# Projection stage: weights in four half blocks instead of three, first block's weights on ScalarE's queue, two input tiles issued first

**Profile.** The page is one execution under the profiler, slowest core; times in us unless marked ns, Lnnn a source line. Parts: engine busy times, 40 slices in busy tenths (PEclk is TensorE's granted clock), DMA queues, the critical chain, the costliest instruction groups (busy, mean ns, idle before and its releaser), DMA issues. The chain is left out here.

```text
span 1922.4 us, 23560 instructions
## 1 busy us (share of the span) xinstructions
PE 1704.8 (89%) x9059; PEld 817.5 (43%) x9059; DVE 520.7 (27%) x1164; ACT 471.2 (25%) x1095; POOL 164.7 (9%) x164
## 2 busy tenths in 40 slices
PE   6988989799997589999769999983999998999994
PEld 3434564456654235555434555541333332333331
DVE  2101110577775123333302333331211111111110
ACT  2244300354442135454400010110111111111110
POOL 0000000222223000000000000001011110111100
PEclk9999999899999689999869999995999999999997
DMA  4141020200003811110055222126899999999984
GB/s 133 46 142 33 7 92 0 98 31 33 33 17 117 278 49 54 38 44 28 33 197 203 88 77 88 55 97 260 324 383 405 403 405 391 393 404 389 397 314 121
DMA packets 80188, 321.98 MB, mean 167 GB/s; under 512 B 16184, under 2 KB 39904, under 8 KB 66416
## 3 DMA queue, kind: packets, MB, share of 16 engines
q1 hardware_dynamic: 64848, 276.54, 37.2%
q0 software_dynamic: 9792, 31.25, 5.9%
q10 hardware_dynamic: 5456, 12.90, 1.8%
HBM read 284.30 MB, written 46.86 MB: 172 GB/s over the span
## 5 line engine op out<-in xcount | busy, mean ns | idle before, releaser
L1501 PE MATMUL ps<-wg,xt 128*128 128x512 f32 x432 | 201.3, 615 | 5.6 <-DMA wg<-w_in 5.6
L2169 PE MATMUL ps<-eu,xsT 128*32 128x512 f32 x1152 | 173.8, 606 | 9.5 <-DMA fu<-w_expert_up 9.5
L260 PE MATMUL ps<-wbuf,wide 128*128 128x512 f32 (+3 forms) x464 | 171.7, 530 | 9.1 <-issue 9.1
L2169 PE MATMUL ps<-eg,xsT 128*32 128x512 f32 x1152 | 173.3, 604 | 4.5 <-DVE hid L2121 3.2
L2169 PE MATMUL ps<-fu,xsT 128*32 128x512 f32 x384 | 173.5, 605 | 0.0
L2169 PE MATMUL ps<-fg,xsT 128*32 128x512 f32 x384 | 173.0, 604 | 0.0
L2169 PE MATMUL ps<-ed,hT 128*32 128x512 f32 x1152 | 169.6, 594 | 1.6 <-ACT hT L2099 1.5
L2169 PE MATMUL ps<-fd,hT 128*32 128x512 f32 x384 | 169.3, 594 | 0.0
L2109 DVE TENSOR_TENSOR xsT<-ps,wnT 128x512 f32<-128x512 f32 x48 | 30.9, 685 | 463.2 <-PE ps L2177 463.2
L1902 PE MATMUL ps<-wb,wide 128*128 128x512 f32 x288 | 135.5, 626 | 12.6 <-DVE mg L1805 6.5
L255 PE MATMUL ps<-wide,wbuf 128*128 128x512 f32 (+1 forms) x384 | 130.9, 504 | 11.4 <-issue 11.4
(11 more groups left out here) (316 smaller groups left out, 2107.8 us busy)
## 6 DMA issues: line engine op xcount, KB each, us to landing
eg<-w_expert_gate SPq DMA_DIRECT2D x23, 2048.0 KB, 18.5
eu<-w_expert_up SPq DMA_DIRECT2D x23, 2048.0 KB, 18.1
ed<-w_expert_down SPq DMA_DIRECT2D x23, 2048.0 KB, 18.3
fg<-w_expert_gate SPq DMA_DIRECT2D x8, 2048.0 KB, 21.4
fu<-w_expert_up SPq DMA_DIRECT2D x8, 2048.0 KB, 14.5
fd<-w_expert_down SPq DMA_DIRECT2D x8, 2048.0 KB, 13.4
gt<-g_dram SPq DMA_DIRECT2D x9, 1024.0 KB, 5.6
wbuf<-w_in SPq DMA_DIRECT2D x8, 1024.0 KB, 5.8
```

The lines of the kernel that those rows point to most:

```text
L260: last = pe.matmul(bank[0:rows(a), 0:n], T.xnT[:, k, c0:c1], w(k)[:, 0:n], start=(k == 0), stop=(k == KC - 1))
L1501: mm = pe.matmul(ps[2 + (n + j) % 2][:, :], xt[:, n, k * P:(k + 1) * P], wg[:, j, k, :], start=(k == 0), stop=(k == KC - 1))
L2169: last = pe.matmul(bank[c, :], rows[:, c], mine if q < 3 else other, start=start, stop=stop)
```

**Old kernel.**

| what | us |
|---|---|
| median of 3 runs | 1924.67 (1921.56 to 1926.98) |
| profiled execution | 1924.24 |
| its span | 1922.40 |
| TensorE busy in the span | 1704.8 (89%) |
| ScalarE / VectorE / GpSimd busy | 471.2 / 520.7 / 164.7 |
| start of the first projection job | 18.41 |
| end of TensorE's last projection job | 346.99 |

**Reference program.**

```python
p = rms_norm(h, w_norm) @ w_in
hq, hf, hv, hg, aq, ak, av, ga, gb = jnp.split(p, SPLITS, axis=-1)
```

**Patch.** There are four slots instead of three; the fourth is rows 4 to 7 of `T.aq`. Block `b` waits, before both halves, for the end of block `b - 2`. Block hv's weights are issued by ScalarE before its table load, input tiles 0 and 1 are issued first on SP's queue, and the constants and `keep` follow.

```diff
         wbuf = m.sb("wbuf", [P, 3, KC // 2, 512])
+        wide_slot = T.aq[:, 4:8, :]
+        wslot = [wbuf[:, n, :, :] for n in range(3)] + [wide_slot]
...
-        w_in = [m.sem(f"w_in{i}") for i in range(3)]
+        w_in = [m.sem(f"w_in{i}") for i in range(4)]
...
             def load_w(b):
                 _, c0, n = blocks[b]
+                if b >= 2:
+                    sp.wait_ge(s_job, ends[b - 2])
                 for u in (2 * b, 2 * b + 1):
-                    if u >= 3:
-                        sp.wait_ge(s_job, ends[(u - 3) // 2])
                     k0 = KC // 2 * (u % 2)
-                    sp.dma_start(wbuf[:, u % 3, :, 0:n],
+                    sp.dma_start(wslot[u % 4][:, :, 0:n],
...
-                                 ).then_inc(w_in[u % 3], 16)
+                                 ).then_inc(w_in[u % 4], 16)
 
             load_x(0)
+            load_x(1)
...
-            load_w(0)
-            load_x(1)
             sp.dma_start(keep[:, :, :], A.c_keep.rearrange("k p n -> p k n")).then_inc(s_keep, 16)
...
-                        pe.wait_ge(w_in[u % 3], 16 * (u // 3 + 1))
-                w = lambda k: wbuf[:, (2 * b + k // (KC // 2)) % 3, k % (KC // 2), :]
+                        pe.wait_ge(w_in[u % 4], 16 * (u // 4 + 1))
+                w = lambda k: wslot[(2 * b + k // (KC // 2)) % 4][:, k % (KC // 2), :]
...
+            for u in range(2):
+                act.dma_start(wslot[u][:, :, :],
+                              A.w_in[0].rearrange("(k p) n -> p k n", p=P)[:, KC // 2 * u:KC // 2 * (u + 1), C_HV:C_HV + 512]
+                              ).then_inc(w_in[u], 16)
             act.preload_act_table_set("natural_log_exp_and_others")
```

**After the run.** The kernel now needs 1.6% less time.

The changed kernel took 1893.34 us (median of 4 runs, 1892.08 to 1895.94) against 1925.83 us for the kernel before (4 runs, 1921.56 to 1928.35); the ratio is 0.9836, 95% interval 0.9818 to 0.9855. So it is 32.5 us faster; 1891 had been forecast, with 1885 to 1898 as the range. The profiled execution took 1892.08 us, with a span of 1890.20 us. The four runs of the kernel before lie up to 6.8 us apart, those of the changed kernel up to 3.9.

The account below looks back on a forecast made before the run. The projection stage was taken as bound by TensorE, except in four gaps between blocks and a head of 18.41 us. Gaps 29.7 plus head 3.4 gave 33.1 us, so 1924.24 became 1891 us, range 1885 to 1898.

Parts of the forecast that it names:

- The gaps: Four TensorE pauses between projection blocks, 20.48 us idle plus 9.23 of slow matmuls; all close, saving 29.7 us.
- the gaps' upper bound: Between projection blocks: saving of 30.5 us if a restart counted as an ordinary job is saved too.
- The cover at the end of block hf: VectorE frees banks before block hq's first jobs need them, first slack 0.5 us; if it fails, 2.65 us lost.
- The head: Before TensorE's first projection job at 18.41 us: reordered loads start it at 15.0, gain 3.4 us, bounds 0.8 to 6.1.
- sign of being right: In the changed trace, the first projection job, job 0, was to start between 12.3 and 17.6 us.
- I take the middle, C = 9.9: At the start: C, VectorE's first run with the constants, moves from 5.86 to 9.9 us; job 0 at 15.0.
- late end: At the start: all 2.1 MB of weights precede the constants, first used at 12.5 us; job 0 at 17.6, gain 0.8.
- early end: At the start: weights take nothing from the constants, first used at 7.2 us; job 0 at 12.3, gain 6.1.
- first rival: At the start: small constant pieces alternate with weights, first used at 13.3 us; no gain there, 1894.5 us; chance 0.15.
- Passing to the end: After the projection: the next stage hangs on its end, so the 33 us saved should reach the kernel's end.
- The rival of a lower clock under unbroken matmuls: Projection: some 300 us of matmuls without pause bring the lower clock; slower, 1931 us with 80 us of it; chance 0.04.
- the one in which the expert stage takes the gain back: Expert stage: its 398 GB/s stream starts independently of the projection, so the time stays 1924 us; chance 0.03.

Follow-up runs that it names:

- one gap back: Changed kernel, but the second half of block hq's weights waits for the end of block hf again; 1902.56 us, ratio 0.9882 to the kernel before.
- second profile: The changed kernel run again unaltered, for comparison in the same rounds as the other experiments; 1895.05 us, ratio 0.9839 to the kernel before.
- head alone: Kernel before with its three slots, only the changed order of loads at the start; 1921.79 us, ratio 0.9981 to the kernel before.
- the weights behind the norm: Changed kernel, but ScalarE issues the first two weight halves after its norm of tile 0; 1896.33 us, ratio 0.9841 to the kernel before.
- the masks late: Changed kernel with weights issued after ScalarE's norm of tile 0 and masks loaded behind the last input tile; 1891.74 us, ratio 0.9824 to the kernel before.

**Why the prediction was right.**

**The gaps: right, in mechanism and size.** All four close, and no wait takes their place. The term was 29.7 us; by the stage end less the head it is 29.34, and with the head left as it was the stage ended 29.60 us earlier, 0.25 of it by the first job (26.29 against 26.04). That slow matmuls behind a pause belong in the price was shown by giving one gap back: 7.3 us for a pause of 5.2. Idle time alone, 20.48, would have missed 9 us. No row stands behind the 0.8 us by which the gaps' upper bound, 30.5, lies above 29.7, and the range's upper end, 1898, is 1.5 us below the sum of its own parts (1893.8, 2.7 and 3); neither mattered, with the gaps at 29.34 us and the median at 1893.34.

**The cover at the end of block hf: right, but thin.** VectorE's release of the first of the four banks, in the changed trace:

```profile
156.15 0.23 DVE L386 TENSOR_SCALAR kT<-epos,oml 128x16 f32<-128x16 f32 x1
```

It ends at 156.38, TensorE starts block hq at 156.71: 0.3 us of slack, where I had worked out 0.5. ScalarE's eviction of that block's first job waits for its own backlog until 164.86, about 1.3 us behind the job's end, and nobody waits for it.

**The head: the mis-sized term.** I gave it 3.4 us with bounds of 0.8 and 6.1. By the next transposes it is 1.4 and 2.2 in the two profiles of the changed kernel, 1.8 and 0.7 in the two other kernels with the same head (head alone, one gap back). Job 0 at 17.71 also lies just outside the 12.3 to 17.6 that I had set as a sign of being right (17.28 in the second profile lies inside), and only 0.04 us ahead of the kernel with four slots and the old head (17.75). The step that failed is "I take the middle, C = 9.9": measured 13.03, beyond my late end of 12.5. I had priced the constants as bytes in a line, at worst behind all of the weights. Beside the weights the same 4 KB vectors landed in 7.4 to 10.0 us; with the weights held back, C was 7.20 to 7.35, my early end. So the first rival's reading fits better, and its C of 13.3 was the better figure; that the pieces take turns one by one is not shown.

That the loss stayed small has two reasons that I had not worked out. With C late, the norm of tile 0 was long done, so TensorE started 0.98 us behind C instead of 1.43. And job 0 took 7.37 us in place of 8.04; but the same job took 8.10 with the same head in another profile, and 7.03 to 9.73 over these kernels, so this part is chance.

The Trainium skill's rule in "DMA: Bandwidth & Descriptors", section "Issuing engines are not separate DMA queues", is that transfers started by different engines run on the same transfer engines and interleave. The traces agree: a second queue did not order anything, it let the weights share, with C at 13.03 beside them and at 7.20 with them held back. The sum by that rule, 30.5 us, is nearer to the 30.72 at the stage end than my 33.1.

**Passing to the end: right.** The rest differs by 1.4 us in the two profiled executions (1576.3 and 1574.9), in favour of the change, which happens to make up most of the head's shortfall. That is luck: the 30.72 us of the stage alone are 2.4 short of my 33.1. The median, 1893.34, lies between my 1891 and the first rival's 1894.5. Across kernels that differ only in the projection the rest moves by 5 us without order, so I put it down to no edit. What makes it move was not tried.

The rival of a lower clock under unbroken matmuls fell: the granted clock is 1.00 over 222.24 us. So did the one in which the expert stage takes the gain back.

**What to carry to other kernels.**

Price a pause of the matmul engine from one consumer to the next, since the slow stretch behind it cost 2 to 3 us for pauses of 4 to 6 us here. One more half block of buffer, borrowed from a tile that is written later, was enough to ask for every block a block ahead, and gave nine tenths of the gain. At the start of a kernel ask for the small vectors that all engines wait for first, and for bulk behind them: issued from a second queue at once, the bulk shared with the constants. One queue in the order of need did that here, with VectorE's first use of them at 7.32 us in place of 13.03; holding the second queue's issue back until 5.85 us, with the masks late, brought job 0 to within 0.4 us of it.

**What the runs showed of the hardware that I had not expected.**

Vectors of 4 KB in 4-byte pieces landed in 4.2 to 4.3 us behind two 512 KB tiles when the weights were issued only from 5.76 us on, and in 8.3 to 10.0 us beside 2 MB from the other queue, whether tiles were ahead of them or not. In the changed kernel the issue itself was held up beside the weights: SP spent 3.98 us on that of the last constant, against 1.67 before and 1.98 with the weights behind the norm.

In the head the profile's clock column does not tell the speed. It is 1.00 in the changed kernel, though the 16 transposes at 14.01 take 0.24 us each and the eight at 24.91 only 0.13. Job 0's own length went from 7.03 to 8.10 us in four profiles of the same head, with no pause ahead of it. Nor does a short pause decide it: in the two kernels with a pause of about 2 us the transposes ahead of it took 0.24 us each, and behind 1.73 us the first job took 7.11 us, behind 2.07 us 8.88.
